# Matmuls of one output tile grouped by weight half in a split-precision encoder layer on Trainium2

## The chip, the cores and the metric

The program runs on all 8 cores of one Trainium2 chip (trn2), each with its own slice of the data. The metric is the device time of the slowest core in microseconds (us); the median of several runs counts.

## What is computed

One layer of a hybrid streaming encoder, all in float32: 1024 prompt frames and 8 x 16 sample frames of width 1024. Cut to what matters:

```python
xn = rms_norm(x, norm_w)
h, gb, gc, q, k, v, g_conv, g_attn = jnp.split(xn @ w_in, SPLITS, axis=-1)
q, k = rms_norm(q), rms_norm(k)                     # per head of 64
y_conv, tail = causal_conv(gc * h, prefix, conv_w)  # depthwise, width 3
y_attn = sink_attention(q, k_band, v_band, valid, sinks)   # chunks c-2, c-1, c of 64
merged = sigmoid(g_conv) * gb * y_conv + sigmoid(g_attn) * y_attn
x = x + merged @ w_out
xn = rms_norm(x, norm_ffn_w)
y = x + (silu(xn @ w_gate) * (xn @ w_up)) @ w_down  # w_down: 2816 x 1024
```

Each core takes 128 prompt frames of its own and one sample row of 16 frames, with a halo of 128 frames for keys and values. All weights go through every core.

## The kernel before

**Layout.** Features lie on the partitions (128 of them), frames on the free axis. A weight block is 128x128; an output tile is 128 output features by all frames, summed in one PSUM bank over the tiles of the input width: k = 0 to 7 (KT) for inputs of width 1024, k = 0 to 21 (FT) for the down projection.

**Units.** The weights arrive as 63 units of 16 blocks (1 MB each), fetched by SyncE (L252) in one fixed order into 5 raw buffers. Units 0 to 5 are keys, queries and values, in plain float32 (L343, L355, L332). From unit 6 on (U_SPLIT) the product is made in two float32r halves. 6 to 21: `h`, `c`, `b`, `gc` in turn; 22 to 25: `ga`; 26 to 29: the output projection; 30 to 51: gate and up, one tile of each per unit; 52 to 62: down. Up to 51 a unit holds two output tiles (t = 0, 1) of 8 blocks; the 8 down tiles of 22 blocks run across the units of 16.

**Splitting.** ScalarE makes the rounded half of a unit (`split_hi`, L568), VectorE the rest, raw minus rounded (`split_lo`, L721), both into one of 4 slots of `w_parts`. ScalarE does it three units ahead and waits for the end of the unit that had the slot (`unit_done`); VectorE two units ahead. The end of VectorE's part (`w_lo`) frees the raw buffer, and SyncE fetches the unit five further on. The activations are split in the same way, rounded half and rest side by side (`xn_parts`, `merged_parts`, `x2_parts`, `hid_parts`).

**A pair.** `both` issues two matmuls per block k into the same bank. L363: rounded weights times both halves of the activations, moving 292 or 288 columns. L365: the rest of the weights times the rounded half of the activations, 146 or 144 columns, added to the first columns. Each has a weight load of its own. In this profile TensorE's matmuls are "PE", its weight loads "PEld". `start` is set on the first L363 of a tile only.

**Who calls it.** `split_tile` (L368 on) does one tile of a unit, or a range `ks` of it; it waits for the weights (`load_wait`: `w_lo`) and for the bank (`bank_read`, VectorE's reading of the unit two before), and where a `ready` is given, for each pair of activation tiles. `split_units_late` interleaves two units in parts so that the last activations may come late: the output units 26 and 27 in parts k = 0-3, 4-5, 6-7 (waiting for `merged_lo`), the feed-forward units 30 and 31 in parts 0-5, 6-7 (for `x2_lo`), with the sums of squares (L482) ahead of the last part. The loop at the end (L536 on) does the down tiles, bank t % 4; in the first one every second k waits for `hid_lo`.

**Around TensorE.** After each unit ScalarE copies the second column half of both banks out (`part`, L584), VectorE adds the first half (`whole` or `hbuf`, L760; this is `bank_read`). In the projection stage VectorE then does the convolution and gates, and TensorE has the attention between the tiles (`between`): scores, transposes (L455), values. In the feed-forward stage GpSimd multiplies by the norm (`gu`, L306), ScalarE applies silu (L635), GpSimd multiplies (`hid`, L312), ScalarE and VectorE split two tiles at a time (`hid_parts`, L638 and L848). Every engine does its steps in a fixed order written out by hand: ScalarE, per unit, `split_hi`, `part`, then silu and `hid_parts` of the unit before; VectorE `split_lo`, then `whole`, then the rest of `hid_parts`.

The lines that the change touches are L360 to L380 and L536 to L552.

Of the kernel before, what the change touches and what calls it, by code (L numbers as in the profile page):

```python
# [26 lines left out]
KT = D // P  # L27
# [4 lines left out]
FT = D_FF // P  # L32
# [10 lines left out]
TC = DEC_T + OWN  # L43
# [3 lines left out]
UNIT = 16  # L47
# [8 lines left out]
U_DOWN = U_FFN + FT  # L56
# [51 lines left out]
def loads(n):  # L108

    return 16 * (n // RAW + (n % RAW > 0))  # L110
# [25 lines left out]
def build(nc, io):  # L136
    ctx = ExitStack()
    with ctx:  # L138
# [3 lines left out]
        def sem(name):  # L142
            return ctx.enter_context(nc.semaphore(name))

        def overlay(*groups):

            out, top = [], 0
            for group in groups:
                with ExitStack() as inner:
                    out.append([inner.enter_context(nc.sbuf_tensor(*buffer)) for buffer in group])  # L150
                top = max(top, sum(-(-4 * int(np.prod(shape[1:])) // 64) * 64 for _, shape, _ in group))
            sb(f"space_{groups[0][0][0]}", [P, top // 4])
            return out
# [35 lines left out]
        banks = ctx.enter_context(nc.psum_tensor("banks", [P, 8, 512], F32))  # L189
# [24 lines left out]
        gu_ready, silu_done, hid_ready, hid_hi, hid_lo = (sem("gu_ready"), sem("silu_done"), sem("hid_ready"), sem("hid_hi"),  # L214
                                                          sem("hid_lo"))
# [7 lines left out]
        def pair(n):  # L223

            b = 2 * (n % 2)
            return banks[:, b:b + 2, :]

        def block_of(n, i, lo=0):

            cols = slice(i * P, (i + 1) * P)  # L230
            return w_parts[:, (n - U_SPLIT) % SLOTS, lo, cols] if n >= U_SPLIT else raw[:, n % RAW, cols]
# [83 lines left out]
        def _(pe):  # L315
            def load_wait(n):
                if n >= U_SPLIT:
                    pe.wait_ge(w_lo, n - U_SPLIT + 1)
                else:
                    pe.wait_ge(w_in[n % RAW], loads(n))  # L320
# [36 lines left out]
                if t == 1:  # L357
                    mm.then_inc(unit_done, 1)

            def both(out, n, i, parts, k, width, first, last):  # L360


                pe.matmul(out[:, 0:2 * width], block_of(n, i, 0), parts[:, k, :, :].rearrange("p e c -> p (e c)"),  # L363
                          start=first, stop=last, skip_group_check=True)
                return pe.matmul(out[:, 0:width], block_of(n, i, 1), parts[:, k, 0, :], start=False, stop=last,  # L365
                                 skip_group_check=True)

            def split_tile(n, t, parts, width, ready=None, ks=range(KT)):  # L368

                if t == 0 and ks[0] == 0:  # L370
                    load_wait(n)
                    pe.wait_ge(bank_read, BANK_READS[n - 2])
                    if n == U_V + 2:
                        pe.wait_ge(v_copied, 3)
                for k in ks:
                    if ready is not None and t == 0 and k % 2 == 0:
                        pe.wait_ge(ready, k // 2 + 1)
                    mm = both(pair(n)[:, t, :], n, KT * t + k, parts, k, width, k == 0, k == KT - 1)
                if t == 1 and ks[-1] == KT - 1:
                    mm.then_inc(unit_done, 1)  # L380

            def split_units_late(n, parts, ready, cuts, squares=()):


                for k0, k1 in zip(cuts, cuts[1:]):
                    if k1 == KT:
                        for m in squares:
                            out_squares(m)
                    for m in (n, n + 1):
                        for t in range(2):  # L390
                            split_tile(m, t, parts, TC, ready if m == n else None, range(k0, k1))
# [116 lines left out]
            for n in range(U_DOWN):  # L508
                if n == U_OUT:
                    split_units_late(n, merged_parts, merged_lo, (0, 4, 6, KT))  # L510
                elif n == U_FFN:
                    split_units_late(n, x2_parts, x2_lo, (0, 6, KT), (U_FFN - 2, U_FFN - 1))
                for t in range(2):
                    kind = kind_of(n)
                    if n in (U_OUT, U_OUT + 1, U_FFN, U_FFN + 1):
                        pass
                    elif kind == "v":
                        if t == 0:
                            v_unit()
                    elif kind == "k":  # L520
                        if t == 0:
                            key_unit()
                    elif n < U_SPLIT:
                        whole_tile(n, t)
                    elif n < U_OUT:
                        if n == U_SPLIT and t == 0:
                            pe.wait_ge(xn_lo, 1)
                        split_tile(n, t, xn_parts, MC)
                    elif kind == "out":
                        split_tile(n, t, merged_parts, TC)  # L530
                    else:
                        split_tile(n, t, x2_parts, TC)
                    between(2 * n + t)


            for t in range(KT):  # L536
                if t < 4:
                    pe.wait_ge(bank_read, BANK_READS[U_DOWN - 2 + t // 2])
                else:
                    pe.wait_ge(y_ready, t - 3)  # L540
                for k in range(FT):
                    n, i = divmod(FT * t + k, UNIT)
                    n += U_DOWN
                    if i == 0:
                        load_wait(n)
                    if t == 0 and k % 2 == 0:
                        pe.wait_ge(hid_lo, k // 2 + 1)
                    mm = both(banks[:, t % 4, :], n, i, hid_parts, k, TC, k == 0, k == FT - 1)
                    if i == UNIT - 1:
                        mm.then_inc(unit_done, 1)  # L550
                    elif k == FT - 1:
                        mm.then_inc(down_done, 1)  # L552
# [486 lines left out]
```

## Time and profile before

| | us |
|---|---|
| three runs | 312.46, 311.98, 310.46 |
| median | 311.98 |
| span of the profiled execution, slowest core (core 0) | 311.0 |
| spans of the 8 cores in it | 305.0 to 311.0 |
| mean granted TensorE clock, core 0 (others) | 0.989 (0.986 to 0.994) |
| busy: matmuls, weight loads | 289.9, 273.1 |
| busy: VectorE, ScalarE, GpSimd | 226.6, 170.7, 77.3 |

The span runs from the first to the last instruction of a core in one profiled execution; the time of a run holds also what lies around it. A matmul's record lasts longer than its columns take to stream, as matmuls are pipelined, so that a busy TensorE is not one at its peak; the distance of starts tells how fast they go. Numbers in brackets behind a row of the timeline are the idle time before it and who ended it.

| stage | units | from about, us | matmul lines |
|---|---|---|---|
| keys, queries, values | 0 to 5 | 7 | L343, L355, L332 |
| projections, attention between | 6 to 25 | 56 | L363, L365 on `xn_parts` |
| output projection | 26 to 29 | 153 | L363, L365 on `merged_parts` |
| gate and up | 30 to 51 | 174 | L363, L365 on `x_parts` |
| down | 52 to 62 | 264 | L363, L365 on `hid_parts` |

### The profile page before, as it was taken

How to read it: one execution, taken by the hardware profiler on the slowest of the kernel's cores; microseconds unless marked ns; L12 is line 12 of the kernel's file. 1: busy time of each engine (PE TensorE's matmuls, PEld its weight loads, DVE VectorE, ACT ScalarE, POOL GpSimd, SP SyncE). 2: the span in 40 equal slices, each digit the busy share in tenths (PEclk: the TensorE clock that was granted, in tenths of full speed). 3: DMA queues.
4: the chain of work that ended last, by engine and by line, in shares of the span. 5: the costliest groups of instructions: out<-in, count | busy, mean ns of one | idle time of the engine just before them, and what ended most of it. 6: DMA issues, size and time to landing. Idle time of an engine off the chain costs nothing. (4 is left out here: it accounts for less than half of the span.)

```text
span 311.0 us, 5431 instructions; the slowest of 8 cores (305.0 to 311.0 us)
## 1 busy us (share of the span) xinstructions
PE 289.9 (93%) x2226; PEld 273.1 (88%) x2226; DVE 226.6 (73%) x280; ACT 170.7 (55%) x254; POOL 77.3 (25%) x67
## 2 busy tenths in 40 slices
PE   0999949999999999999979989999999999899996
PEld 0689837797989898989879989999999999899995
DVE  0286089799987988897859856878778786697631
ACT  1204141747485575947748756757575757665500
POOL 1100000000000000003640037776868585400000
PEclk9999979999999999999998999999999999999999
DMA  6999950593766575646864738595969586669000
GB/s 128 258 318 304 341 184 2 179 368 132 272 262 192 191 274 204 232 177 230 269 224 151 305 137 300 182 322 182 321 198 326 208 311 229 266 241 363 29 9 19
DMA packets 12689, 68.74 MB, mean 221 GB/s; under 512 B 1892, under 2 KB 3704, under 8 KB 4728
## 3 DMA queue, kind: packets, MB, share of 16 engines
q1 hardware_dynamic: 12664, 68.39, 63.6%
q8 instruction: 17, 0.28, 0.4%
q14 instruction: 8, 0.07, 0.1%
HBM read 67.49 MB, written 0.90 MB: 220 GB/s over the span
## 5 line engine op out<-in xcount | busy, mean ns | idle before, releaser
L721 DVE TENSOR_TENSOR w_parts<-raw,w_parts 128x2048 fp32r<-128x2048 f32 x57 | 134.9, 2371 | 0.0
L568 ACT ACTIVATE w_parts<-raw 128x2048 fp32r<-128x2048 f32 x57 | 108.9, 1913 | 13.6 <-DMA raw<-in_w 7.1
L363 PE MATMUL banks<-x_parts,w_parts 128*128 128x288 f32 x352 | 87.4, 343 | 1.0 <-DVE whole L760 0.9
L363 PE MATMUL banks<-xn_parts,w_parts 128*128 128x292 f32 x320 | 81.1, 344 | 0.2 <-DVE hbuf L760 0.2
L365 PE MATMUL banks<-x_parts,w_parts 128*128 128x144 f32 x352 | 80.9, 230 | 0.0
L365 PE MATMUL banks<-xn_parts,w_parts 128*128 128x146 f32 x320 | 73.5, 230 | 0.0
L363 PEld LDWEIGHTS banks<-x_parts,w_parts 128*128 128x128 f32 x352 | 66.3, 188 | 1.5 <-issue 1.2
L365 PEld LDWEIGHTS banks<-x_parts,w_parts 128*128 128x128 f32 x352 | 67.5, 192 | 0.0
L363 PEld LDWEIGHTS banks<-xn_parts,w_parts 128*128 128x128 f32 x320 | 60.1, 188 | 2.9 <-issue 2.1
L365 PEld LDWEIGHTS banks<-xn_parts,w_parts 128*128 128x128 f32 x320 | 61.1, 191 | 0.1
L363 PE MATMUL banks<-hid_parts,w_parts 128*128 128x288 f32 x176 | 43.1, 340 | 1.2 <-DVE hid_parts L848 1.2
L306 POOL TENSOR_TENSOR gu<-whole,rms 128x288 f32<-128x288 f32 x22 | 37.6, 1711 | 23.7 <-DVE whole L760 23.3
L297 POOL TENSOR_TENSOR merged<-o,conv 128x32 f32<-128x32 f32 x4 | 8.9, 2233 | 133.2 <-DVE o L811 133.2
L365 PE MATMUL banks<-hid_parts,w_parts 128*128 128x144 f32 x176 | 40.3, 229 | 0.0
L363 PEld LDWEIGHTS banks<-hid_parts,w_parts 128*128 128x128 f32 x176 | 33.1, 188 | 1.3 <-DVE hid_parts L848 1.3
L365 PEld LDWEIGHTS banks<-hid_parts,w_parts 128*128 128x128 f32 x176 | 33.7, 191 | 0.0
L760 DVE TENSOR_TENSOR whole<-banks,part 128x288 f32<-128x288 f32 (+1 forms) x38 | 17.3, 454 | 22.2 <-ACT part L584 22.2
L312 POOL TENSOR_TENSOR hid<-silu,gu 128x144 f32<-128x144 f32 x22 | 25.8, 1171 | 21.5 <-ACT silu L635 10.2
L363 PE MATMUL banks<-merged_parts,w_parts 128*128 128x288 f32 x64 | 17.8, 366 | 2.3 <-DVE merged_parts L843 1.5
L343 PE MATMUL banks<-xw,raw 128*128 128x274 f32 x32 | 11.8, 543 | 7.8 <-DMA raw<-in_w 7.8
L343 PEld LDWEIGHTS banks<-xw,raw 128*128 128x128 f32 x32 | 8.4, 269 | 10.8 <-DMA raw<-in_w 8.5
L584 ACT ACTIVATE part<-banks 128x288 f32<-128x288 f32 (+1 forms) x42 | 16.9, 403 | 1.0 <-PE banks L365 1.0
(124 smaller groups left out, 288.9 us busy)
## 6 DMA issues: line engine op xcount, KB each, us to landing
raw<-in_w SPq DMA_DIRECT2D x62, 1024.0 KB, 6.0
x<-in_x SPq DMA_DIRECT2D x4, 274.0 KB, 7.8
raw<-in_w SPq DMA_DIRECT2D x4, 256.0 KB, 9.2
out_y<-y SPq DMA_DIRECT2D x8, 72.0 KB, 1.7
keys_s<-in_cache_k SPq DMA_DIRECT2D x1, 128.0 KB
cache_v<-in_cache_v SPq DMA_DIRECT2D x1, 128.0 KB
out_k_own<-keys SPq DMA_DIRECT2D x1, 128.0 KB, 6.8
out_v_own<-v SPq DMA_DIRECT2D x1, 128.0 KB, 5.9
```

The costliest lines, as they stand in the source:

```text
L297: gp.tensor_tensor(m[:, :, 0:DEC_T], o_p[:, :, 0:DEC_T], c[:, :, 0:DEC_T], ALU.add)
L306: gp.tensor_tensor(gu[:, f % 2], whole[:, f % 2, :, 0:TC], rms2[:, :].unsqueeze(1).broadcast_to([P, 2, TC]), ALU.mult).then_inc(gu_ready, 1)
L312: gp.tensor_tensor(hid[:, f % 4, :], silu[:, f % 2, :], gu[:, f % 2, 1, :], ALU.mult).then_inc(hid_ready, 1)
L343: mm = pe.matmul(pair(U_K)[:, t, 0:XC], block_of(U_K, 2 * k + t), xw[:, k, :], start=(k == 0), stop=(k == KT - 1))
L363: pe.matmul(out[:, 0:2 * width], block_of(n, i, 0), parts[:, k, :, :].rearrange("p e c -> p (e c)"), start=first, stop=last, skip_group_ch ...
L365: return pe.matmul(out[:, 0:width], block_of(n, i, 1), parts[:, k, 0, :], start=False, stop=last, skip_group_check=True)
L568: act.activation(w_parts[:, m % SLOTS, 0, :], raw[:, n % RAW, :], ACT.Copy).then_inc(w_hi, 1)
L584: act.activation(part[:, n % 2, :, 0:cols], pair(n)[:, :, cols:2 * cols], ACT.Copy).then_inc(part_ready, 1)
L721: dve.tensor_tensor(w_parts[:, m % SLOTS, 1, :], raw[:, n % RAW, :], w_parts[:, m % SLOTS, 0, :].bitcast(F32), ALU.subtract).then_inc(w_lo, 1)
L760: dve.tensor_tensor(out, pair(n)[:, :, 0:cols], part[:, n % 2, :, 0:cols], ALU.add).then_inc(bank_read, 1)
```

## The change

Within each tile, or each range of k that is issued together, all matmuls with the rounded half of the weights are issued first, then all those with the rest. `both` is replaced by `high` and `low`. In the down loop the k of one tile that lie in the same unit make one range. The number of matmuls and weight loads, the semaphores and what signals them stay: `unit_done` and `down_done` are raised by the last matmul of the range, which is a `low`. The waits for activations (`ready`, `hid_lo`) now stand ahead of the `high` of their k, with no `low` of the range issued before them.

```diff
@@ -357,11 +357,13 @@
                 if t == 1:
                     mm.then_inc(unit_done, 1)
 
-            def both(out, n, i, parts, k, width, first, last):
-
-
-                pe.matmul(out[:, 0:2 * width], block_of(n, i, 0), parts[:, k, :, :].rearrange("p e c -> p (e c)"),
-                          start=first, stop=last, skip_group_check=True)
+            def high(out, n, i, parts, k, width, first, last):
+
+                return pe.matmul(out[:, 0:2 * width], block_of(n, i, 0), parts[:, k, :, :].rearrange("p e c -> p (e c)"),
+                                 start=first, stop=last, skip_group_check=True)
+
+            def low(out, n, i, parts, k, width, last):
+
                 return pe.matmul(out[:, 0:width], block_of(n, i, 1), parts[:, k, 0, :], start=False, stop=last,
                                  skip_group_check=True)
 
@@ -375,7 +377,9 @@
                 for k in ks:
                     if ready is not None and t == 0 and k % 2 == 0:
                         pe.wait_ge(ready, k // 2 + 1)
-                    mm = both(pair(n)[:, t, :], n, KT * t + k, parts, k, width, k == 0, k == KT - 1)
+                    high(pair(n)[:, t, :], n, KT * t + k, parts, k, width, k == 0, k == KT - 1)
+                for k in ks:
+                    mm = low(pair(n)[:, t, :], n, KT * t + k, parts, k, width, k == KT - 1)
                 if t == 1 and ks[-1] == KT - 1:
                     mm.then_inc(unit_done, 1)
 
@@ -538,15 +542,17 @@
                     pe.wait_ge(bank_read, BANK_READS[U_DOWN - 2 + t // 2])
                 else:
                     pe.wait_ge(y_ready, t - 3)
-                for k in range(FT):
-                    n, i = divmod(FT * t + k, UNIT)
-                    n += U_DOWN
-                    if i == 0:
-                        load_wait(n)
-                    if t == 0 and k % 2 == 0:
-                        pe.wait_ge(hid_lo, k // 2 + 1)
-                    mm = both(banks[:, t % 4, :], n, i, hid_parts, k, TC, k == 0, k == FT - 1)
-                    if i == UNIT - 1:
+                for n in range(FT * t // UNIT, (FT * (t + 1) - 1) // UNIT + 1):
+                    ks = range(max(0, UNIT * n - FT * t), min(FT, UNIT * (n + 1) - FT * t))
+                    if (FT * t + ks[0]) % UNIT == 0:
+                        load_wait(U_DOWN + n)
+                    for k in ks:
+                        if t == 0 and k % 2 == 0:
+                            pe.wait_ge(hid_lo, k // 2 + 1)
+                        high(banks[:, t % 4, :], U_DOWN + n, (FT * t + k) % UNIT, hid_parts, k, TC, k == 0, k == FT - 1)
+                    for k in ks:
+                        mm = low(banks[:, t % 4, :], U_DOWN + n, (FT * t + k) % UNIT, hid_parts, k, TC, k == FT - 1)
+                    if (FT * t + k) % UNIT == UNIT - 1:
                         mm.then_inc(unit_done, 1)
                     elif k == FT - 1:
                         mm.then_inc(down_done, 1)
```

## Rows read from the trace of the kernel before

**Rows 1.** The page: span, busy us (share) of each engine, granted clock in 40 slices.
```profile
span 311.0 us, 5431 instructions; the slowest of 8 cores (305.0 to 311.0 us)
...
PE 289.9 (93%) x2226; PEld 273.1 (88%) x2226; DVE 226.6 (73%) x280; ACT 170.7 (55%) x254; POOL 77.3 (25%) x67
...
PEclk9999979999999999999998999999999999999999
```

**Rows 2.** Waits in all, 184 to 266 us (us in total, times, longest).
```profile
ACT hid_parts L638 <- POOL hid L312: 19.8, 10, 2.2
DVE whole L760 <- ACT part L584: 18.0, 11, 3.0
POOL hid L312 <- ACT silu L635: 9.7, 12, 2.2
```

**Rows 3.** The timeline, 238.2 to 243.7 us: start, duration, engine, line.
```profile
238.32 2.00 POOL L312 TENSOR_TENSOR hid<-silu,gu 128x144 f32<-128x144 f32 x1 [0.50 <-ACT silu L635]
...
240.36 0.45 ACT L638 ACTIVATE hid_parts<-hid 128x288 fp32r<-128x288 f32 x1 [2.18 <-POOL hid L312]
...
240.71 1.90 ACT L568 ACTIVATE w_parts<-raw 128x2048 fp32r<-128x2048 f32 x1
...
242.51 0.39 ACT L584 ACTIVATE part<-banks 128x288 f32<-128x288 f32 x1
...
243.01 0.46 DVE L760 TENSOR_TENSOR whole<-banks,part 128x288 f32<-128x288 f32 x1 [3.04 <-ACT part L584]
...
243.61 0.37 PE L363 MATMUL banks<-x_parts,w_parts 128*128 128x288 f32 x1
```

**Rows 4.** Waits in all, 56 to 153.3 us.
```profile
ACT probs L665 <- DVE soft L894: 14.5, 4, 5.3
...
ACT part L584 <- PE banks L365: 1.0, 1, 1.0
```

**Rows 5.** The timeline of TensorE, 305.2 to 307.6 us (PEld: weight loads).
```profile
305.26 0.19 PEld L363 LDWEIGHTS banks<-hid_parts,w_parts 128*128 128x128 f32 x1
305.33 0.34 PE L363 MATMUL banks<-hid_parts,w_parts 128*128 128x288 f32 x1
305.37 0.19 PEld L365 LDWEIGHTS banks<-hid_parts,w_parts 128*128 128x128 f32 x1
305.50 0.23 PE L365 MATMUL banks<-hid_parts,w_parts 128*128 128x144 f32 x1
305.51 0.19 PEld L363 LDWEIGHTS banks<-hid_parts,w_parts 128*128 128x128 f32 x1
...
307.52 0.34 PE L363 MATMUL banks<-hid_parts,w_parts 128*128 128x288 f32 x1
```

**Rows 6.** The timeline, runs of equal matmuls merged, 27 and 180 us.
```profile
27.29 4.14 PE L355 MATMUL banks<-xw,raw 128*128 128x146 f32 x32
...
180.13 1.02 PE L482 MATMUL banks<-x_sq,ones 128*128 128x144 f32 x7
```

**Rows 7.** The timeline around TensorE's two longest late waits.
```profile
160.01 0.23 PE L365 MATMUL banks<-merged_parts,w_parts 128*128 128x144 f32 x1
161.78 0.40 PE L363 MATMUL banks<-merged_parts,w_parts 128*128 128x288 f32 x1 [1.54 <-DVE merged_parts L843]
...
268.35 0.23 PE L365 MATMUL banks<-hid_parts,w_parts 128*128 128x144 f32 x1
...
269.74 0.40 PE L363 MATMUL banks<-hid_parts,w_parts 128*128 128x288 f32 x1 [1.15 <-DVE hid_parts L848]
```

**Rows 8.** Windows, 157.6 to 166.1 us, all cores (PEclk: granted clock): core 0, core 1.
```profile
157.60:166.10 8.50, 6.96 (x45) 6.80 (x44) 5.75 (x6) 5.28 (x8) 2.92 (x2) 0.80 0.63 226
...
157.60:166.10 8.50, 8.14 (x65) 8.00 (x66) 7.14 (x11) 8.17 (x11) 0.00 (x0) 1.00 0.64 216
```

**Rows 9.** The timeline at the lower clock, 163.8 to 164.3 us.
```profile
163.81 0.54 PE L363 MATMUL banks<-merged_parts,w_parts 128*128 128x288 f32 x1
...
164.26 0.54 PE L363 MATMUL banks<-merged_parts,w_parts 128*128 128x288 f32 x1
```

## The prediction, made before the change was run

> **What bounds the kernel now.** I read the page first: the slowest core spans 311.0 us, TensorE is busy 93% of it, and its weight loads 88% [rows 1]. That looks like a kernel that stands and falls with TensorE. Two further views say it does not, for most of its length.
>
> The first is the table of waits in the feed-forward stage [rows 2]. ScalarE, VectorE and GpSimd wait there only for one another: ScalarE for `hid` of GpSimd (19.8 us), VectorE for `part` of ScalarE (18.0 us), GpSimd for `silu` of ScalarE (9.7 us). No wait of theirs for TensorE is in that answer. The timeline shows one turn of this ring [rows 3]: GpSimd writes `hid` until 240.32, ScalarE splits it at 240.36, splits a weight unit from 240.71, evacuates `part` at 242.51, VectorE adds it until 243.47, and only then, at 243.61, does TensorE begin its next unit. `part` has no wait behind its row: the unit that it evacuates was there. So TensorE is busy, yet it goes at the ring's pace: its matmuls fill the time, they don't set it.
>
> The second is the same table for the projection stage, 56 to 153 us [rows 4]. ScalarE waits 14.5 us for VectorE in the softmax alone; for TensorE it waits once for 1.0 us ahead of `part`, and no row of that answer has VectorE waiting for TensorE. VectorE's own chain (its halves of the weight splits, the convolution, the softmax sums) sets this stage.
>
> TensorE is last in two places: from 161.78, when it is let go by `merged_parts`, to the squares near 180 us; and from 269.74, when it is let go by `hid_parts`, to the end [rows 7].
>
> **How long a pair takes, alternating.** In the last stage the first half's matmul (L363, 288 columns) starts at 305.33 and again, nine pairs on, at 307.52: 0.243 us a pair [rows 5]. The second half's matmul (L365, 144 columns) starts 0.17 after the first one, and the next first one 0.07 after that. The loads tell why. The load for L363 starts at 305.26, with the short matmul ahead of it; the load for L365 follows 0.11 later (305.37), the next one only at 305.51, with the next short matmul. So a load occupies 0.11 us; 144 columns stream in 0.06, too short to hide one, 288 columns stream in 0.12 and hide one. I read the pair as 0.12 (load for L363, beginning with the short matmul, 0.01 of it to hand over) plus 0.12 (288 columns).
>
> **Long run.** The nearest rows are runs of equal matmuls that each stream 0.12 us: 32 of them in 4.14 us, the last 0.29 long, are 0.124 apart; seven in 1.02 are 0.122 apart [rows 6]. A run of L363 should go at 0.122. I take that; the two rows are its bounds.
>
> **Short run.** No row shows one L365 behind another. From below: the 0.07 at which a matmul now follows L365, if loads were no limit. From above: the 0.13 from the load of L365 to its matmul (305.37 to 305.50), if each load began only with the matmul ahead of it. Nearest is the distance of two loads when the matmul between them is the one that waits for its load, and that is the case in a short run: 0.11. I take 0.11 for each but the first follower in a run, whose load starts with the stream ahead of it as now: 0.122. A run of r pairs then saves 0.011 r - 0.012 us.
>
> The Trainium skill, "TensorE: Matmul & The Clock Gate", section "Back-to-back issue gap", gives about 81 ns a matmul for a sustained stream of load and matmul at 128 columns. By it the short run would go at about 0.082, and the sum below would be 5.9 us lower, near 305.5. The loads of rows 5 stand 0.11 apart, so I don't follow it; it lies between my forecast and rival E.
>
> **What lies on the path.** (a) 161.78 to 180 us: 8 pairs of the first two output units (runs of 2), 32 of the next two (runs of 8), 24 of the first two feed-forward units (runs of 6): 64 pairs, 12 runs, 0.70 - 0.14 = 0.56; the first pairs run at the lower clock, where a pair is 0.45 [rows 9] and twice the load (0.21) with twice the long stream (0.24) leaves nothing to save, so 0.5. (b) After the first down tile: 7 tiles of 22 pairs, cut by the units of 16 into 16 runs: 154 x 0.011 - 16 x 0.012 = 1.5. (c) The projection stage (320 pairs) and the feed-forward stage behind its first units: nothing, the rings above hide it; TensorE will only wait longer for `whole`. Its unit signals come earlier and nobody waits for them. (d) Loads of weights: SyncE's issues follow VectorE's split, not TensorE; they move with the rings. Nothing.
>
> **What the new order costs.** In the first down tile TensorE passes k = 16 to 19 and then waits for the last `hid_parts` (k = 20). Today 4 whole pairs stand ahead of that wait and 2 behind it (0.49). Afterwards 4 long matmuls stand ahead, 2 long and 6 short behind: 2 x 0.122 + 6 x 0.11 = 0.91. The signal comes when it came, as the ring makes it, so +0.42. If the wait's cover were not gone, it would be nothing. In the units cut into parts (output, first feed-forward) the wait stands ahead of a part's first matmul in both orders: nothing.
>
> **The clock.** That wait grows from 1.15 us by the 4 shorts (0.44) and by 16 faster pairs (0.18), to about 1.8. After the wait of 1.54 at 160 us the granted clock of core 0 fell to 1.2 GHz for a stretch: mean 0.80 in the window, the same on cores 2, 3, 4 and 6, while cores 1, 5 and 7 kept 1.00 after an equal wait [rows 8]. After today's 1.15 the slices of core 0 (7.8 us each, the 35th holds it) show no such drop [rows 1]. Such a stretch (20% of 8.5 us lost at half rate is 3.4 us long) passes 3.4 / 0.453 = 7.5 pairs instead of 14 [rows 9]: 1.6 us. Bounds 0 and 1.6; I take five in eight, 1.0.
>
> **Sum.** -0.5 - 1.5 + 0.42 + 1.0 = -0.6 us on the profiled execution, whose span (311.0) is about 1.0 below the median of the runs (311.98). Predicted: 311.4 us.
>
> **The rivals.**
> - B, no gain in the short run (spacing 0.12: each load still starts with the matmul ahead). For it: both loads for L363 in rows 5 start with the short matmul ahead of them. Against: the load 0.11 after another. Then +0.5 (6 shorts of 0.121) + 1.0: 313.5. Chance 0.22.
> - D, the projection stage gives its share too, because a small wait for TensorE below the table's threshold sits in VectorE's chain. For it: with TensorE busy for 93% of the span [rows 1] such a wait would be easily hidden. 40 runs of 8: 320 x 0.011 - 40 x 0.012 = 3.0 more, 308.4. Chance 0.13.
> - E, short matmuls follow each other at 0.07 as if loads were free: 0.04 more on 210 pairs, 8.4 us: 303.0. Against: today the pair pays for a load. Chance 0.03.
> - C, slower: in a short run a load is held until the matmul ahead is under way and the matmul needs the whole 0.13 behind its load. From a spacing of 0.121 on the new order loses; at 0.13 a pair is 0.252, TensorE is last in every stage, and 912 pairs lose 0.009 each: +8.2, + 0.5 + 1.0: 321.7. Against: the 0.13 contains the long stream that L365 has to wait for today. Chance 0.09. Its extreme, load and short stream one behind the other, is 0.17, a pair 0.292, +44 us; I give it 0.01 of the rest.
>
> The Trainium skill has a rule for that extreme (the same page, Part 3, "The mechanism": a load overlaps a matmul in flight only where their row groups differ; here all use the whole array). By it today's pair would be 0.11 + 0.12 + 0.11 + 0.06 = 0.40 us; the 0.243 of rows 5 speaks against it.
>
> That the change does what it says I don't doubt: the same matmuls, loads and signals, in another order, with every sum still opened by its first long matmul.
>
> **How the numbers follow.** My forecast: 0.50. With B (0.22) and D (0.13) the range is 307.6 to 314.8: from D less its spread of runs (0.8) to B with the whole clock stretch (313.5 + 0.6) and the spread of the three runs (0.7). C, E and the rest (0.15) are left out. Faster by over 1% (below 308.9; 1% is about what a measurement can tell from no change): D and E, 0.16. Slower by over 1% (above 315.1): C, its extreme and a little of B, 0.12. Within 1%: 0.72.
>
> **What would show it.** Right: loads of L365 about 0.11 apart within a run, long matmuls 0.122 apart; feed-forward units as far apart as now (16 x 0.243, and a little more for the waits: 3.9 to 4.0) with the longest waits of TensorE for `whole`; the wait for the last `hid_parts` near 1.8 us; the end of a down unit 3.7 us after its start. Wrong: shorts at 0.12 or more (B, C), or a projection stage shorter by some 3 us (D). A feed-forward stage that gets shorter by more than 0.5 us would refute the ring.

## The result: 0.4% slower, and the profile after

The changed kernel took 313.13 us (median of 20 runs, 311.39 to 314.16) where the kernel before, run beside it, took 311.91 (20 runs). The ratio is 1.0044, 95% interval 1.0027 to 1.0061, or about 1.4 us more. In some executions the cores of one die run at a lower granted clock throughout; ratios, here and below, are of the others. I had forecast 311.4, which is 0.6 less, and had given rival B (no gain in the pair, a longer wait, the clock behind it) 313.5.

The page after (slowest core, core 2; answers to rows 1):

```profile
span 311.4 us, 5431 instructions; the slowest of 8 cores (306.3 to 311.4 us)
...
PE 289.8 (93%) x2226; PEld 273.0 (88%) x2226; DVE 226.7 (73%) x280; ACT 170.7 (55%) x254; POOL 77.3 (25%) x67
...
PEclk9998979999999999999999999999999999799998
```

The page hardly moves, but for a new dip of the granted clock in the 35th slice. The timeline of TensorE in the down stage of that core, equal matmuls merged into runs, answers to rows 5 (L362 is the long matmul of 288 columns, L367 the short one of 144):

```profile
287.86 1.01 PE L367 MATMUL banks<-hid_parts,w_parts 128*128 128x144 f32 x8
288.71 2.06 PE L362 MATMUL banks<-hid_parts,w_parts 128*128 128x288 f32 x14
290.61 1.68 PE L367 MATMUL banks<-hid_parts,w_parts 128*128 128x144 f32 x14
292.12 0.47 PE L362 MATMUL banks<-hid_parts,w_parts 128*128 128x288 f32 x2
```

The order is the new one: 14 long, then 14 short. From the first long (288.71) to the next run of long ones (292.12) 14 pairs take 3.41 us, 0.2436 a pair. It was 0.243 before [rows 5]. Nothing was gained per pair. The loads show how it divides; the timeline of the weight loads there:

```profile
287.86 0.86 PEld L367 LDWEIGHTS banks<-hid_parts,w_parts 128*128 128x128 f32 x7
288.64 1.49 PEld L362 LDWEIGHTS banks<-hid_parts,w_parts 128*128 128x128 f32 x11
```

With the last load 0.19 long, the short run's loads are (0.86 - 0.19) / 6 = 0.112 apart, as I had it. The long run's are (1.49 - 0.19) / 10 = 0.130 apart, where I had 0.122. The median distance of two starts is 0.132 in the long runs and 0.111 in the short ones: together 0.243.

The waits of the feed-forward stage, 184 to 266 us, answer to rows 2:

```profile
ACT hid_parts L644 <- POOL hid L312: 19.8, 10, 2.2
DVE whole L766 <- ACT part L590: 18.0, 11, 3.0
POOL hid L312 <- ACT silu L641: 9.7, 12, 2.2
```

All three are as they were, to the tenth. The projection stage kept its 14.5 us of ScalarE behind VectorE too. What did change is the wait in the first down tile; the timeline of core 4, whose clock stayed full (answers to rows 7):

```profile
262.30 0.73 PE L362 MATMUL banks<-hid_parts,w_parts 128*128 128x288 f32 x4
264.59 0.53 PE L362 MATMUL banks<-hid_parts,w_parts 128*128 128x288 f32 x2 [1.56 <-DVE hid_parts L854]
264.96 0.79 PE L367 MATMUL banks<-hid_parts,w_parts 128*128 128x144 f32 x6
265.58 1.53 PE L362 MATMUL banks<-hid_parts,w_parts 128*128 128x288 f32 x10
```

The four long matmuls stand ahead of the wait, which is 1.56 us idle now (1.14 on the same core before), and behind it come two long and six short, 0.99 us until the next tile. And after it the clock falls on four of eight cores; windows 265.5 to 274 us, cores 2, 4 and 5 (the last three numbers: granted clock, DMA share, GB/s):

```profile
265.50:274.00 8.50, 6.96 (x44) 6.72 (x44) 6.34 (x6) 5.17 (x6) 1.12 (x2) 0.80 0.59 211
...
265.50:274.00 8.50, 8.50 (x71) 8.50 (x70) 8.43 (x8) 6.38 (x6) 0.00 (x0) 1.00 0.76 254
...
265.50:274.00 8.50, 8.44 (x43) 8.45 (x44) 7.13 (x6) 5.21 (x4) 0.00 (x0) 0.60 0.67 237
```

Cores 2, 3 and 7 show 0.80, core 5 shows 0.60, the others 1.00. In the profile before all eight show 1.00 in that window. So the stages can be laid side by side. Lengths in us from the first matmul of a stage to the first of the next (for down: to its last), by the starts of each tile name:

| core | projection | output | gate and up | down | clock after the wait |
|---|---|---|---|---|---|
| before, 0 | 97.33 | 20.85 | 89.42 | 44.15 | 1.00 |
| before, 1 | 97.32 | 19.64 | 89.64 | 44.11 | 1.00 |
| before, 4 | 97.70 | 20.86 | 89.41 | 44.13 | 1.00 |
| after, 4 | 97.64 | 20.86 | 89.38 | 44.56 | 1.00 |
| after, 1 | 97.33 | 20.92 | 89.40 | 44.57 | 1.00 |
| after, 3 | 97.76 | 19.65 | 90.00 | 46.16 | 0.80 |
| after, 5 | 97.77 | 20.86 | 89.41 | 47.73 | 0.60 |

The down stage changed most: by 0.44 on the cores whose clock stayed full, by 2.0 where the clock fell once and by 3.6 where it stayed down for twice as long. The output stage is 1.2 shorter where the clock did not fall behind its own wait, with the old order as with the new. On just these cores the gate and up stage grew too: 90.0 (cores 2 and 3), where cores 1, 5 and 7 before had 89.64 to 89.69. The timeline of core 2 shows where, in the first feed-forward unit:

```profile
171.92 0.72 PE L362 MATMUL banks<-x_parts,w_parts 128*128 128x288 f32 x4
173.01 0.53 PE L362 MATMUL banks<-x_parts,w_parts 128*128 128x288 f32 x2 [0.36 <-DVE x_parts L843]
173.38 0.79 PE L367 MATMUL banks<-x_parts,w_parts 128*128 128x144 f32 x6
```

TensorE waits there for the activations of k = 4, with the short matmuls of k = 0 to 3 moved behind the wait. On core 1 before, the matmul of k = 4 starts 0.18 us after the one ahead of it, where the usual distance is 0.07, and the view lists no wait. It is the same effect as in the down tile, and smaller.

### The profile page after: what moved, and what is told of

It is laid out like the page before. It is cut to its first block and busy times, and to the rows that moved or that the text cites. A ratio compares the mean times of both kernels' runs of the same rounds, so it can differ in the third digit from the quotient of the medians.

```text
span 311.4 us, 5431 instructions; the slowest of 8 cores (306.3 to 311.4 us)
## 1 busy us (share of the span) xinstructions
PE 289.8 (93%) x2226; PEld 273.0 (88%) x2226; DVE 226.7 (73%) x280; ACT 170.7 (55%) x254; POOL 77.3 (25%) x67
## 5 line engine op out<-in xcount | busy, mean ns | idle before, releaser
L362 PE MATMUL banks<-x_parts,w_parts 128*128 128x288 f32 x352 | 57.0, 302 | 1.9 <-DVE whole L766 1.3
L362 PE MATMUL banks<-xn_parts,w_parts 128*128 128x292 f32 x320 | 52.2, 305 | 0.2 <-DVE hbuf L766 0.2
L362 PEld LDWEIGHTS banks<-x_parts,w_parts 128*128 128x128 f32 x352 | 48.5, 189 | 2.7 <-issue 2.1
L362 PEld LDWEIGHTS banks<-xn_parts,w_parts 128*128 128x128 f32 x320 | 44.4, 189 | 3.0 <-issue 2.1
L367 PE MATMUL banks<-x_parts,w_parts 128*128 128x144 f32 x352 | 45.1, 269 | 0.0
L367 PEld LDWEIGHTS banks<-x_parts,w_parts 128*128 128x128 f32 x352 | 44.1, 191 | 0.0
L367 PE MATMUL banks<-xn_parts,w_parts 128*128 128x146 f32 x320 | 40.5, 269 | 0.0
L367 PEld LDWEIGHTS banks<-xn_parts,w_parts 128*128 128x128 f32 x320 | 39.7, 191 | 0.0
L362 PE MATMUL banks<-hid_parts,w_parts 128*128 128x288 f32 x176 | 28.4, 308 | 1.5 <-DVE hid_parts L854 1.5
L362 PEld LDWEIGHTS banks<-hid_parts,w_parts 128*128 128x128 f32 x176 | 25.0, 197 | 1.8 <-DVE hid_parts L854 1.8
L367 PE MATMUL banks<-hid_parts,w_parts 128*128 128x144 f32 x176 | 22.2, 273 | 0.0
L367 PEld LDWEIGHTS banks<-hid_parts,w_parts 128*128 128x128 f32 x176 | 21.9, 195 | 0.0
L355 PEld LDWEIGHTS banks<-xw,raw 128*128 128x128 f32 x128 | 17.9, 205 | 0.8 <-DMA raw<-in_w 0.4
L355 PE MATMUL banks<-xw,raw 128*128 128x146 f32 x128 | 18.2, 305 | 0.0
```

The lines of the kernel that those rows point to most:

```text
L355: mm = pe.matmul(pair(n)[:, t, 0:MC], block_of(n, KT * t + k), xw[:, k, S0:], start=(k == 0), stop=(k == KT - 1))
L362: return pe.matmul(out[:, 0:2 * width], block_of(n, i, 0), parts[:, k, :, :].rearrange("p e c -> p (e c)"), start=first, stop=last, skip_g ...
```

## The experiments

Two theories were to be told apart. **P**: the order is neutral pair by pair, and the whole loss is at one wait, that for the last `hid_parts`. **R**: grouping costs a little everywhere, or disturbs the ring. Beside them I tested what the forecast stood on (the rings) and what it had missed (the 0.132). Ratios are to the kernel before, run on the same chip.

### Only the first down tile grouped, and all but the first down tile

```diff
--- kernel before
+++ first down tile only
             for t in range(KT):
...
+                if t == 0:
+                    for n in range(FT * t // UNIT, (FT * (t + 1) - 1) // UNIT + 1):
...
+                    continue
                 for k in range(FT):
```

The inner loops are those of the change. The second kernel is its mirror: the change, with the old loop and `both` for t = 0.

> Only the first down tile is grouped; the other 62 tiles alternate as before. Theory P (the order costs nothing per pair; the whole loss is the cover taken from the wait for the last hid_parts, 0.4 to 0.5 us, and the lower clock that follows the longer wait): all of the loss is here, ratio 1.003 to 1.006 to the kernel before, wait of 1.5 to 1.6 us idle instead of 1.15. Rival R (the loss is spread over all grouped runs, by a slower pair or a disturbed ring): one of 63 tiles carries little of it, ratio 1.000.

> All tiles grouped but the first down tile, which alternates. P: ratio 0.999 to 1.001, a wait of 1.1 to 1.2 us idle at hid_parts and no drop of the granted clock behind it. R: ratio 1.004, as the whole change had.

Measured: 1.0061 (1.0031 to 1.0090) for the first down tile alone, 0.9977 (0.9953 to 1.0002) for all the others. The timeline of the first kernel, core 0:

```profile
263.83 0.73 PE L370 MATMUL banks<-hid_parts,w_parts 128*128 128x288 f32 x4
266.07 0.53 PE L370 MATMUL banks<-hid_parts,w_parts 128*128 128x288 f32 x2 [1.51 <-DVE hid_parts L874]
266.44 0.79 PE L375 MATMUL banks<-hid_parts,w_parts 128*128 128x144 f32 x6
```

and of the second:

```profile
264.98 0.23 PE L375 MATMUL banks<-hid_parts,w_parts 128*128 128x144 f32 x1
266.38 0.40 PE L373 MATMUL banks<-hid_parts,w_parts 128*128 128x288 f32 x1 [1.17 <-DVE hid_parts L876]
```

The down stage is 44.54 to 44.58 us on five cores of the first and 46.14 to 46.17 on the three whose clock fell; 44.12 to 44.15 on all eight of the second, none of which lost the clock there. The output tiles that the change touches are 100 (92 up to unit 51, 8 down tiles; the 63 in the expectation is the number of units), and one of them carries the loss that the times show. The spans of all cores say how much it is, averaged over the executions on this chip: 308.2 us in the kernel before (25 executions), 309.5 with the first down tile grouped (8), 308.1 with all the others (12). The first is 1.25 longer (standard error 0.2).

P holds in the main, and R falls as the cause of the 1.4 us. It is not quite nothing: in the second kernel the gate and up stage takes 90.0 on cores 2 and 6, against 89.7 on cores 3, 6 and 7 of the first, with the same wait of 0.35 for `x_parts`. These are the cores whose clock stayed full in the output stage, so they are still 0.6 us ahead of those whose clock fell, and the ratio shows nothing of it.

### Work put into the wait, in the old order and in the new

```diff
+                ks = [(t, k) for k in range(FT)]
+                if t == 0:
+                    ks = [(0, k) for k in range(FT - 2)] + [(1, k) for k in range(6)] + [(0, FT - 2), (0, FT - 1)]
+                elif t == 1:
+                    ks = [(1, k) for k in range(6, FT)]
-                for k in range(FT):
...
+                for tt, k in ks:
...
```

The third kernel does the same in the grouped order: k = 0 to 15 and 16 to 19 of the first tile, k = 0 to 5 of the second, then k = 20 and 21 of the first.

> Alternating order as before; six pairs of the second down tile are put ahead of the last two of the first, into the wait for hid_parts. P: the wait of 1.15 us holds work, idle under 0.1, ratio 0.996 (1.15 to 1.3 us less). Rival R2 (the wait is not on the path, or what is filled in waits in its turn for weights or banks): ratio 1.000.

> The alternating order with the wait filled once more, for a second interval. Its first trace showed the wait for hid_parts filled but 0.43 us idle left at the next unit's weights, so that 0.8 of 1.3 us is gained: ratio 0.997. If the wait were off the path: 1.000.

> The whole change, with the range of the first down tile cut at k = 20 and the first six k of the second tile issued (grouped) into the wait. Theory P: the loss is gone, since the short matmuls of k = 16 to 19 are again ahead of the wait and no wait of over 1 us is left there; ratio to the kernel before 0.996 to 0.999. Rival R (grouping costs elsewhere): 1.001 to 1.004.

Measured: 0.9987 (0.9959 to 1.0016), which settles nothing; again, 0.9961 (0.9928 to 0.9994); with the grouped order 0.9964 (0.9935 to 0.9994). The timeline of the last, core 1:

```profile
268.21 0.47 PE L362 MATMUL banks<-hid_parts,w_parts 128*128 128x288 f32 x2
...
269.27 0.56 PE L367 MATMUL banks<-hid_parts,w_parts 128*128 128x144 f32 x4
270.29 1.85 PE L362 MATMUL banks<-hid_parts,w_parts 128*128 128x288 f32 x12 [0.45 <-DVE w_parts L733]
```

The last two k of the first tile (268.21) follow without a gap; 1.6 us later TensorE waits 0.45 for the next weight unit. In all three profiles the down stage is 43.40 to 43.45 us on all eight cores: 0.7 less than before, not the 1.15 to 1.3 that I had expected, as the weights were late next. No core lost the clock there. With the wait filled, the two orders are equal (0.9961 and 0.9964), and rival R of the last one falls. The gain over the kernel before is better read from the stage, 0.7 us or 0.2%, than from the ratios, whose intervals are wide; the mean span of all cores, over all executions, is lower by 0.5 to 0.8 us in the three (standard errors 0.2 to 0.3).

### Short matmuls left out, stage by stage

```diff
-                pe.matmul(out[:, 0:2 * width], block_of(n, i, 0), ...)
+                mm = pe.matmul(out[:, 0:2 * width], block_of(n, i, 0), ...)
+                if U_FFN <= n < U_DOWN:
+                    return mm
```

The second kernel of these has n < U_OUT there, the third n > U_DOWN + 1.

> Alternating order as before, but the matmuls with the rest of the weights are left out in the 22 feed-forward units (352 of them, the product is then rounded-weights only). Ring theory (ScalarE, VectorE and GpSimd set this stage): under 1 us less, the feed-forward units start as far apart as before (about 4 us), ratio 0.997 to 1.002. Rival (TensorE sets it): 352 x 0.111 = 39 us less, ratio 0.875.

> Alternating order, matmuls with the rest of the weights left out in the projection units 6 to 25 (320 of them). Ring theory: the stage from the first of these units to the first output unit (97 us before) gets under 3 us shorter, since VectorE and ScalarE set it. Rival (TensorE sets it): 320 x 0.111 = 35 us shorter.

> Alternating order, matmuls with the rest of the weights left out in the down units 54 to 62 (144 of them). TensorE sets this stage in both theories: 144 x 0.111 = 16 us less, less what the splits of the weights (VectorE 2.4 us a unit against 16 x 0.132 = 2.1 us) then hold back, so 12 to 16 us less. Under 5 us less would mean that the weights set this stage as well.

Measured in the feed-forward stage: ratio 0.9908 (0.9883 to 0.9933), the stage 86.3 to 87.0 us instead of 89.4 to 89.7. Leaving out 39 us of TensorE's work gained 2.4 to 3.1 of this stage, more than the 1 us expected. Nearly all of it lies at the start. `part`, ScalarE's evacuation of a unit, comes once a unit, 22 times; the first and the last of them, core 0 of the kernel before:

```profile
182.99 0.39 ACT L584 ACTIVATE part<-banks 128x288 f32<-128x288 f32 x1
...
265.33 0.40 ACT L584 ACTIVATE part<-banks 128x288 f32<-128x288 f32 x1
```

and of this kernel:

```profile
178.41 0.39 ACT L586 ACTIVATE part<-banks 128x288 f32<-128x288 f32 x1
...
260.60 0.39 ACT L586 ACTIVATE part<-banks 128x288 f32<-128x288 f32 x1
```

From the first to the last it is 82.34 us before and 82.19 now: with the short matmuls gone the ring goes round as it did. The time ahead of the first `part` is 2.0 to 2.7 shorter (8.9 to 9.1 before, 6.2 to 6.8 now), and there, up to the first feed-forward units, the prediction had TensorE last. Waits of that kernel, 184 to 260 us, slowest core:

```profile
PE banks L363 <- DVE whole L762: 22.6, 12, 3.5
...
ACT hid_parts L640 <- POOL hid L312: 17.9, 9, 2.2
DVE whole L762 <- ACT part L586: 17.4, 10, 3.0
```

TensorE now stands 22.6 us waiting for `whole`, and the ring's own waits are nearly those of rows 2.

In the projection stage 35 us of work left out made it 95.6 to 97.6 us long instead of 97.3 to 97.7, but the output stage is as much longer (up to 21.35 instead of 20.85): only TensorE's first output unit came earlier. What ends the stage for the others, VectorE's last `merged_parts`, comes 105.7 to 106.3 us after the first projection matmul, and 105.7 to 106.2 before. So nothing was gained. The timelines of core 3, before:

```profile
50.59 0.52 PE L363 MATMUL banks<-xn_parts,w_parts 128*128 128x292 f32 x1
...
156.29 0.46 DVE L843 TENSOR_TENSOR merged_parts<-merged,merged_parts 128x288 fp32r<-128x288 f32 x1 [1.30 <-ACT merged_parts L631]
```

and without the short matmuls:

```profile
51.70 0.52 PE L363 MATMUL banks<-xn_parts,w_parts 128*128 128x292 f32 x1
...
157.39 0.46 DVE L845 TENSOR_TENSOR merged_parts<-merged,merged_parts 128x288 fp32r<-128x288 f32 x1 [1.30 <-ACT merged_parts L633]
```

In the down units the stage fell from 44.1 to between 30.9 and 31.6, 12.6 to 13.2 less of the 16 left out; 1.5 to 2.2 of the rest are waits for `w_parts`. So TensorE sets the down stage, and neither of the two long stages. In both of these the mean granted clock fell (0.93 to 0.97) with TensorE's idle time, and the stages were no longer for it.

### Sizes changed tile by tile, in both orders

```diff
+        SWEEP = {2: (272, 128, TC), 3: (256, 128, TC), 4: (224, 128, TC), 5: (192, 128, TC), 6: (288, 64, TC), 7: (288, 128, 96)}
...
+                        wide, rows, narrow = SWEEP.get(t, (2 * TC, 128, TC))
+                        pe.matmul(banks[0:rows, t % 4, 0:wide], block_of(...)[:, 0:rows], <hid_parts>[:, 0:wide], ...)
```

A third kernel has (columns long, weight columns, columns short, weight columns) of (288, 128, 144, 64), (288, 64, 144, 64), (144, 128, 144, 128), (288, 32, 144, 32), (288, 128, 288, 128) in tiles 2 to 6.

> Grouped order; in the down tiles 2 to 5 the long matmuls move 272, 256, 224 and 192 columns instead of 288 (the rest of the columns is left out), in tile 6 they load 64 instead of 128 weight columns, in tile 7 the short ones move 96 instead of 144. T1 (each matmul costs the longer of its streaming plus 12 ns and a load of 111 ns, in whatever order): starts in the long runs 132, 125, 119, 111, 111 ns apart; 132 in tile 6; short runs 111 everywhere, in tile 7 too. T2 (in a long run the next load starts late, and load plus hand-over take 132 whatever streams): 132 for every width down to 192, and about 122 or less in tile 6.

> The same sizes in the alternating order. T1: pairs of 243, 236, 230, 222, 222 ns in tiles 1 to 5, 243 in tiles 6 and 7: the same as the sum of a long and a short of the grouped kernel, tile by tile. T2: the alternating pair hides its load differently, so its times part from the grouped sums by 5 ns or more in some tile.

> Grouped order; refined T1: a matmul lasts the longer of its own streaming plus some 10 ns and the load of the next one (111 ns for 128 weight columns, about 57 for 64). Down tile 2, short matmuls with 64 weight columns: 132 in the long run, 68 to 72 in the short run. Tile 3, 64 in both: 132 and 68 to 72. Tile 4, both 144 columns with 128 weight columns: 111 and 111. Tile 5, 32 weight columns in both: 132 and 68 to 72. Tile 6, both 288 columns: 132 and 132. The rival (a fixed cost for each instruction, 111 at least, whatever is loaded) has 111 in the short runs of tiles 2, 3 and 5. Parts of weights and columns are left out or added twice in these tiles.

Measured, core 4 of each; steps are the median distances of two starts within a run, the pair is the distance of the first and the last long matmul of the tile, over 21, in ns:

| long: columns, weights | short: columns, weights | long step | short step | sum | alternating pair |
|---|---|---|---|---|---|
| 288, 128 | 144, 128 | 132 | 111 | 243 | 243.3 |
| 272, 128 | 144, 128 | 126 | 112 | 238 | 236.6 |
| 256, 128 | 144, 128 | 118 | 112 | 230 | 228.4 |
| 224, 128 | 144, 128 | 114 | 112 | 226 | 223.3 |
| 192, 128 | 144, 128 | 112 | 111 | 223 | 223.3 |
| 288, 64 | 144, 128 | 132 | 111 | 243 | 200.1 |
| 288, 128 | 96, 128 | 132 | 112 | 244 | 242.4 |
| 288, 128 | 144, 64 | 132 | 67 | 199 | |
| 288, 64 | 144, 64 | 132 | 67 | 199 | |
| 144, 128 | 144, 128 | 111 | 111 | 222 | |
| 288, 32 | 144, 32 | 132 | 69 | 201 | |
| 288, 128 | 288, 128 | 132 | 132 | 264 | |

The runs can be read off the merged timeline. Of the grouped sweep, tiles of 256 columns and of 192:

```profile
276.85 1.84 PE L555 MATMUL banks<-hid_parts,w_parts 128*128 128x256 f32 x14
278.53 1.68 PE L559 MATMUL banks<-hid_parts,w_parts 128*128 128x144 f32 x14
280.05 1.15 PE L555 MATMUL banks<-hid_parts,w_parts 128*128 128x256 f32 x8
...
287.25 1.97 PE L555 MATMUL banks<-hid_parts,w_parts 128*128 128x192 f32 x16
289.05 1.93 PE L559 MATMUL banks<-hid_parts,w_parts 128*128 128x144 f32 x16
290.82 0.63 PE L555 MATMUL banks<-hid_parts,w_parts 128*128 128x192 f32 x4
```

14 pairs of 256 columns in 3.20 us, 16 of 192 in 3.57: 0.229 and 0.223. Of the third kernel, the short run with 64 weight columns:

```profile
274.46 1.24 PE L560 MATMUL banks<-hid_parts,w_parts 128*64 128x144 f32 x16
275.54 0.47 PE L556 MATMUL banks<-hid_parts,w_parts 128*128 128x288 f32 x2
```

16 in 1.08 us, 0.067 each. And of the alternating sweep, where the long matmul loads 64 columns:

```profile
292.07 0.30 PE L551 MATMUL banks<-hid_parts,w_parts 128*64 128x288 f32 x1
...
293.47 0.30 PE L551 MATMUL banks<-hid_parts,w_parts 128*64 128x288 f32 x1
```

Seven pairs in 1.40 us, 0.200 each.

The loads of that tile show both halves of the 200:

```profile
292.01 0.13 PEld L551 LDWEIGHTS banks<-hid_parts,w_parts 128*64 128x64 f32 x1
292.08 0.19 PEld L554 LDWEIGHTS banks<-hid_parts,w_parts 128*128 128x128 f32 x1
292.21 0.14 PEld L551 LDWEIGHTS banks<-hid_parts,w_parts 128*64 128x64 f32 x1
```

From the long one's small load to the short one's it is 0.067 (median of the tile), on to the next 0.133. With equal loads, in the kernel before, the same two distances are 0.108 and 0.135 (medians of the down stage; rows 5 show three such loads, 0.11 and 0.14 apart).

T1 holds for equal loads: each step follows the width until a load of 111 ns takes over, and grouped and alternating agree within 3 ns. T2, a load that starts late, would have kept 132 at every width; it falls. Both missed the 200 ns: with 64 columns to load for the long matmul the grouped tile takes 243 and the alternating one 200. The refined rule covers every line within 3 ns: a matmul lasts the longer of its own streaming (67 at 144 columns, 118 at 256, 132 at 288, about 2 + 0.45 ns a column) and the load of **the next one** (111 for 128 weight columns). Alternating with a small load for the long one, the short matmul has only the small load beside it (132 + 67 = 199); grouped, it has another short one's load of 111 beside it. That the load is the next one's and not the matmul's own rests on the alternating tile with unequal loads, where the own load would have made 243 (it is 200 on all eight cores), and on the load starts above; in the runs of the third kernel both readings give the same.

## Why the prediction was wrong, point by point

- **The direction** was wrong: 0.6 less was forecast, 1.4 more measured. The time lay within the range by luck, not by the mechanism: the 2.0 us that were to be saved did not come. Rival B's sum (+0.5 and +1.0) is what happened, but not for B's reason. B had short matmuls at 0.12; they go at 0.111, and it is the long ones that take more than I said.
- **The step that failed** is the one headed "Long run". I put it at 0.122 and called the rows of plain float32 matmuls (0.122 and 0.124) its bounds; it measures 0.132. Those rows are 0.12 us apart, but of another kind: each is one of two records of a plain float32 matmul of 144 or 146 columns (the 64 matmuls of L355 have 128 records), and not 288 float32r columns. With 0.132 and 0.111 the pair is the old 0.243, and the terms (a) -0.5 and (b) -1.5 are nothing. Behind it stands the split of the alternating pair in "How long a pair takes". Its two parts were the right ones, a load that the short matmul cannot hide and a long stream, but I sized them 0.12 and 0.12; they are 0.111 and 0.132. The 0.01 that I gave to the load as a hand-over belongs to the long stream, and stays with it in any order. What would have helped is the sum itself: it was measured, and a gain needed a reason why its parts, in another order, should add up to less. With equal loads there is none.
- **Short run**: 0.11 forecast, 0.111 measured. Right, as was the reason, a load of 0.11 behind a load. The 81 ns a matmul that the Trainium skill ("TensorE: Matmul & The Clock Gate", "Back-to-back issue gap") gives for a stream of load and matmul at 128 columns does not fit here: with loads of 128 weight columns the step is 111 to 112 ns for 144 and for 96 moving columns, and with 64 weight columns 67. The rule that the prediction took from Part 3 of the same page of the Trainium skill ("The mechanism"), that a load overlaps a matmul in flight only where their row groups differ, does not hold here either: stream and load one behind the other would make a step of 132 + 111 = 243, and it is 132. The same section also lets a load run ahead when it goes to the background weight buffer, and with that these steps agree.
- **The rings**: right. The projection stage did not move (97.3 to 97.8 us), and with its short matmuls left out VectorE's last `merged_parts` comes no earlier. The feed-forward ring took 82.3 us from the first to the last `part` before and after, and 82.2 with 39 us of work left out.
- **The parts of the first feed-forward unit**: "nothing" was wrong. I looked only at waits ahead of a part's first matmul; within the part k = 0 to 5 there is one ahead of k = 4, and it lost its cover as in the down tile. It cost 0.35 us, on the cores whose clock had stayed full in the output stage.
- **The cover of the wait**: +0.42 forecast, 0.44 measured in the stage lengths; the idle time is 1.56 where I had 1.8, which held two terms: the 0.44 is there, the 0.18 of faster pairs is not.
- **The clock**: I took five in eight of 1.6 us. It fell on 4 of 8 cores in the change and 3 of 8 with only the first down tile grouped, and on none in the profiles with the wait at 1.11 to 1.19 or filled. A fall cost 1.6 us, on one core 3.2, which is beyond my upper bound. Right in kind; that the 1.0 fits is partly luck, as nothing I had told on how many cores the clock would fall. Clock and cover were not measured apart. Together they fit: 0.44, and 1.6 on three or four of eight cores, make 1.0 to 1.2 on the mean core, and with only the first down tile grouped the mean span of all cores grew by 1.25 (standard error 0.2).
- **Weights**: "Nothing" was right for the change, but they are late next: 0.45 us behind the filled wait.

## What to carry to other kernels

Reorder matmuls where it changes what each one hides: a matmul here costs the longer of its own stream and the next one's weight load, so with equal loads any order gives the same sum, and with unequal loads the large load belongs beside the long stream. Before pricing TensorE's work, ask who waits for it: with 93% busy it set only the last of the three large stages, and the start of the one ahead of it. Leaving its work out, stage by stage, tells which. And look at what stands ahead of every wait, also one within a range: four short matmuls moved behind it cost 0.44 us and, on about half of the cores, 1.6 us of clock, for a reordering that returned nothing, while six pairs of the next tile put into it gave 0.7 us.

## What was not expected of the hardware

- A float32r matmul takes some 0.45 ns a moving column: 67, 118, 126 and 132 ns at 144, 256, 272 and 288 columns, where no longer load stands beside it (132 with 128, 64 and 32 weight columns alike). One of the two records of a plain float32 matmul of 144 columns takes 122 [rows 6]. Why that is 10 ns less than 288 columns of float32r stays open.
- The granted clock fell behind the wait for the last `hid_parts` on 14 of 32 cores where it was 1.51 to 1.61 us (the change, its first tile alone, the two grouped kernels with changed sizes), and on none of 40 where it was 1.11 to 1.19 (the kernel before and four others). One fall lasted twice as long as the rest (0.60 in the 8.5 us window against 0.80). Why it falls on one core and not on the next, behind equal waits, stays open.
- In the profile after, the granted clock of cores 0 to 3 was 0.81 for some 10 us between 24 and 40 us, in the keys, queries and values stage, where both kernels are the same; in the profile before it was not. So spans of single profiles are not compared here, only stages behind it and ratios of many executions.
